# Lower parts of the in-projection's weights in the heads: from GpSimd to VectorE

### What is the reference?

```python
# D_MODEL 2048, SEQ 512, BATCH 1, 4 mLSTM heads of 256, D_FF 5632, all float32
h = rmsnorm(x, g_norm1) * (1.0 + sc1) + sh1
proj = h @ w_in                                   # 2048 x 5648: the in-projection
mq, mk, mv, mo, gpre, aq, ak, av = jnp.split(proj, cuts, axis=-1)
qk = silu(centred_depthwise_conv(concat([mq, mk]), w_conv, b_conv))
h_fwd = mlstm_chunkwise(q, k, v, li_f, lf_f)      # per head, and once more backwards
hm = head_layernorm(h_fwd + h_bwd)
m_out = sigmoid(mo) * hm * g_mlstm_out
a_out = rmsnorm(windowed_gqa(rope(aq), rope(ak), av, sink), g_attn_out)
x = x + gt1 * (concat([m_out, a_out]) @ w_out)
h = rmsnorm(x, g_norm2) * (1.0 + sc2) + sh2
x = x + gt2 * ((silu(h @ w_gate) * (h @ w_up)) @ w_down)
return rmsnorm(x, g_final)
```

### What was edited?

GpSimd no longer forms lower parts in the stage of the heads: there it only raises the variances to the power -1/2, and then waits until all lower parts of the in-projection are there. VectorE forms them instead, one per step of `body`, behind the step's modulation, combining and weighing and ahead of its layer norm, output and convolutions.

```diff
@@ gpsimd
-            def lo(s, par):
-                pool.wait_ge(whi_ok, s + 1)
-                pool.tensor_tensor(wlo[par][:], wraw[par][:], whi[par][:].bitcast(F32), ALU.subtract)\
-                    .then_inc(wlo_ok, 1)
-
-            def body(h, mixing, steps=8, last=NB):
-                for j in range(steps):
-                    if not isinstance(h, int) or 5 + 8 * h + j < last:
-                        lo(5 + 8 * h + j, (1 + j) % 2)
-                    if mixing and j == 4:
-                        pool.wait_ge(var_ok, h)
-                        pool.tensor_tensor(rs, ve, halfneg, ALU.pow).then_inc(rs_ok, 1)
-
-            pool.wait_ge(wlo_ok, 13)
+            def norm(h):
+
+                pool.wait_ge(var_ok, h)
+                pool.tensor_tensor(rs, ve, halfneg, ALU.pow).then_inc(rs_ok, 1)
+
             with pool.Fori(1, HEADS) as h:
-                body(h, True)
-            body(4, True)
-            body(5, False, steps=4)
-
+                norm(h)
+            norm(4)
+            pool.wait_ge(wlo_ok, NB)
@@ vector
+            def lower(s, par):
+
+                dve.wait_ge(whi_ok, s + 1)
+                V_.tensor_tensor(wlo[par][:], wraw[par][:], whi[par][:].bitcast(F32), ALU.subtract).then_inc(wlo_ok, 1)
+
@@ vector, body
                         combine(m, j - 1)
                     if mixing and j < 4:
                         weigh(m, j)
+                    if not isinstance(h, int) or 5 + 8 * h + j < NB:
+                        lower(5 + 8 * h + j, (1 + j) % 2)
                     if mixing and j == 5:
                         layer_norm(m)
                     if mixing and j == 6:
```

### Where does the old version spend its time?

One profiled execution on the slowest core, in us unless ns is written; L12 is line 12 of the kernel. 1 busy time (PEld: TensorE's weight loads), 2 busy tenths in 40 slices (PEclk: granted clock), 3 DMA queues, 4 the chain that ended last, 5 costly groups with the idle time before them and its releaser, 6 DMA issues.

```text
span 2426.9 us, 27227 instructions
## 1 busy us (share of the span) xinstructions
PE 2278.1 (94%) x10372; PEld 1888.2 (78%) x10372; DVE 1544.6 (64%) x1752; ACT 892.5 (37%) x1041; POOL 249.1 (10%) x89
## 2 busy tenths in 40 slices
PE   4898989899997899899999999999999799999997
PEld 4776868787885788788888888888888688888886
DVE  5667565656577557667877887788878434444443
ACT  4233222223235522354444444444444333333332
POOL 0000333333331111100000000000000000000000
PEclk7789989999998999899999999999999899999998
DMA  9843434353453168424444443444443654555452
GB/s 342 293 152 104 168 110 174 104 190 107 171 175 143 61 233 320 162 70 156 165 139 137 138 166 130 140 146 156 150 144 125 271 186 181 199 183 198 182 199 114
DMA packets 188065, 405.27 MB, mean 167 GB/s; under 512 B 9152, under 2 KB 67792, under 8 KB 172368
## 3 DMA queue, kind: packets, MB, share of 16 engines
q1 hardware_dynamic: 174960, 388.01, 45.1%
q10 hardware_dynamic: 13024, 16.13, 1.9%
HBM read 384.19 MB, written 19.92 MB: 167 GB/s over the span
## 4 chain that ended last, share of the span: by engine, by line
PE 78%; DVE 13%; issue 4%; ACT 2%; DMA 1%; SPq 1%; POOL 0%; DVEq 0%; ACTq 0%; POOLq 0%
PE ps L1712 23%; PE ps L1713 23%; PE ps L1714 23%; DVE acc L1051 2%; DVE qk L1254 2%; PE ps L1846 1%; PE ps L1767 1%; DVE acc L1284 1%; DVE qk L1251 1%; PE ps L2120 1%; PE ps L1859 1%; PE ps L1857 1%; PE ps L1961 1%; PE ps L1746 1%; DMA fr<-in_w_ada 1%
## 5 line engine op out<-in xcount | busy, mean ns | idle before, releaser
L885 ACT ACTIVATE whi<-wraw 128x1024 fp32r<-128x1024 f32 x200 | 212.1, 1061 | 261.6 <-PE ps L1714 137.2
L1712 PE MATMUL ps<-h_hi,whi 128*128 128x512 f32 x720 | 288.2, 400 | 13.9 <-DVE h_lo L1080 13.9
L1712 PE MATMUL ps<-d_hi,whi 128*128 128x512 f32 x704 | 276.7, 393 | 15.6 <-DVE d_lo L1656 8.3
L1545 DVE TENSOR_TENSOR wlo<-wraw,whi 128x1024 fp32r<-128x1024 f32 x200 | 240.8, 1221 | 76.9 <-ACT whi L885 76.9
L1713 PE MATMUL ps<-h_lo,whi 128*128 128x512 f32 x720 | 283.9, 394 | 0.0
L1714 PE MATMUL ps<-h_hi,wlo 128*128 128x512 f32 x720 | 283.3, 393 | 0.0
L1714 PE MATMUL ps<-d_hi,wlo 128*128 128x512 f32 x704 | 275.8, 392 | 0.0
L1713 PE MATMUL ps<-d_lo,whi 128*128 128x512 f32 x704 | 275.8, 392 | 0.0
L1654 DVE TENSOR_TENSOR wlo<-wraw,whi 128x2048 fp32r<-128x2048 f32 x44 | 100.8, 2291 | 267.0 <-ACT whi L950 267.0
L1712 PE MATMUL ps<-whi,sk_hi 128*128 128x512 f32 x640 | 251.8, 393 | 4.6 <-DVE u2b L1585 4.6
L1714 PE MATMUL ps<-whi,sk_lo 128*128 128x512 f32 x640 | 249.6, 390 | 0.0
(11 more groups left out here) (294 smaller groups left out, 3884.7 us busy)
## 6 DMA issues: line engine op xcount, KB each, us to landing
araw<-in_w_ada SPq DMA_DIRECT2D x64, 1024.0 KB, 5.7
wraw<-in_w_gate SPq DMA_DIRECT2D x88, 512.0 KB, 3.8
wraw<-in_w_up SPq DMA_DIRECT2D x88, 512.0 KB, 4.7
d_raw<-aT_keep SPq DMA_DIRECT2D x44, 1024.0 KB, 4.8
wraw<-in_w_down SPq DMA_DIRECT2D x44, 1024.0 KB, 7.1
wraw<-in_w_in SPq DMA_DIRECT2D x39, 1024.0 KB, 5.3
acc<-in_w_up SPq DMA_DIRECT2D x40, 512.0 KB, 5.5
fr<-in_w_ada SPq DMA_DIRECT2D x32, 512.0 KB, 7.2
```

The source lines that it names most:

```text
L885: A(EHI[e % 4], src, ACT.Copy).then_inc(uhi_ok, 1)
L1545: V_.tensor_tensor(ELO[e % 4], src, EHI[e % 4].bitcast(F32), ALU.subtract).then_inc(ulo_ok, 1)
L1712: pe.matmul(o, w_hi, m_hi, start=first, stop=False)
```

### How fast was the old version?

| what | value |
|---|---|
| median of 3 runs (lowest, highest) | 2427.79 us (2424.16, 2429.18) |
| profiled execution: its time, its span | 2428.71 us, 2426.9 us |
| TensorE (PE) busy | 2278.1 us, 94% |
| VectorE (DVE) busy | 1544.6 us, 64% |
| ScalarE (ACT) busy | 892.5 us, 37% |
| GpSimd (POOL) busy | 249.1 us, 10% |
| GpSimd's 34 lower parts in the heads (line 503) | 159.9 us, 4704 ns each |
| mean granted TensorE clock | 0.961 |

### What did the forecast say?

TensorE was taken to set the pace in the heads, waiting mainly for VectorE at the ends of heads 1 to 3. 21.6 - 5.5 + 2 - 2 = +16 us and a little for clock gave 2444 us, range 2428 to 2456.

### Faster or slower?

Run time went up by 0.8%.

| | before | changed |
|---|---|---|
| median | 2427.61 us (4 runs, 2424.16 to 2429.18) | 2446.23 us (4 runs, 2442.41 to 2448.03) |
| ratio to before | | 1.008, 95% interval 1.0067 to 1.0094 |
| span of the profiled execution | 2426.9 us | 2444.2 us |
| GpSimd busy | 249.1 us | 89.0 us |
| VectorE busy | 1544.6 us | 1552.1 us |

The change costs 18.6 us, 0.8%. VectorE took over 34 subtractions and is busy only 7.5 us longer: 34 of 2.27 us are 77 us, so some 70 us of its busy time before were not work.

What follows compares the result with a forecast made beforehand.

Steps and rivals of the forecast that it cites:

- what VectorE's order does to head 1: Head 1: lower parts behind mixing work make TensorE wait 3.2 us, three times 4.4 us and about 5.2 us, together 21.6 us.
- The lower clock: TensorE after the new waits: a lower clock adds "a little" to the sum of +16 us.
- The end of head 1: TensorE's wait there shrinks by about 5.5 us, without holds and with TensorE itself later.
- Heads 2 and 3: Two lower parts ahead of the convolutions wait for upper parts, delaying VectorE about as holds did: 1 us more each.
- The last rotations: Rotations on VectorE, no longer held up by GpSimd's subtractions, give back some 2 us.
- The way in which the time would have ended on the other side: New waits only replace head 1's end wait, all three ends shorten: most of 21.8 us goes, about 2416 us; faster 0.09.

### Why was the prediction nearly right, and which terms were off?

The forecast was 2444 us; 2446.23 us were measured. It expected 16 us and a little more, and 18.6 us came. The main step, what VectorE's order does to head 1, came as forecast; that the total came so close is in part luck, since terms that the sum had too small or had left out nearly cancel.

- **The main cause: in head 1, TensorE waits for lower parts that stand behind VectorE's mixing work.** Head 1 is 23.1 us longer, and all other stretches together are 5.8 us shorter. TensorE mixes one slot later in head 1 than in the other heads, so a slot that before needed only GpSimd's lower part now needs VectorE's combining and weighing of products that TensorE has just made. The forecast was five waits of 3.2, three times 4.4 and 5.2 us, 21.6 us; five waits of 21.3 us in all, the longest 5.3 us, were measured. With the lower parts of head 1 ahead of its mixing work, and as many subtractions on VectorE, these waits were gone and the kernel took 2418.72 us, 0.3% less than the kernel before, which took 2424.9 us beside it. With only head 1's lower parts on VectorE, 8 of the 34, and GpSimd forming the later ones, it took 2445.64 us, 0.9% more than before and so the whole loss. VectorE's load is therefore not the cause.
- **The lower clock was the term mis-sized.** The forecast put "a little" on it. In head 1 TensorE's busy time rose from 93.1 to 101.2 us, 8.1 us for the same instructions. It worked 29.1 us there at the lower of its two clock levels, 14.0 us before, by the clock records of the traces; that is about 7.5 of the 8.1 us. Behind a wait of 4.33 us, for instance, its products came every 0.43 instead of 0.23 us for about 6 us. With the waits taken away the busy time was 91.0 us. The Trainium skill, page "TensorE: Matmul & The Clock Gate", section "Wait — 56ns, not 53.3ns?", has 426.7 ns from start to start for products of 512 columns at 1.2 GHz; the 0.43 us here agree.
- **The end of head 1** was to give back 5.5 us by a shorter wait. TensorE's wait there fell from 9.5 to 5.6 us, by 3.9 us, less than forecast; another of 2.6 us for the normalised head, which the forecast did not name, vanished: 6.5 us together.
- **A gain was left out of the sum.** Ahead of head 1's mixing, GpSimd's first subtraction held VectorE up in head 0's convolution (four steps 7.52 us before, 3.11 us now), and TensorE's wait for the gate columns fell from 7.1 to 2.7 us. That the changed kernel reaches head 1's mixing 5.0 us sooner is this, for the most part. With 1.0 us more than forecast at the end of head 1 and 1.1 us more behind head 3, it nearly offsets the 8.1 us. That these cancel is the luck in the forecast.
- **Heads 2 and 3** were to lose 1 us each: they are 0.3 and 2.0 us longer. The reason given was that VectorE waits there for two upper parts ahead of the convolutions, and so loses what it gains by no longer being held up while GpSimd subtracts. It held: in head 2 such holds had cost 8.4 us, and waiting for these two upper parts and subtracting takes 8.5 us. With these two lower parts put behind the convolutions in heads 2 and 3, and all else as in the changed kernel, TensorE's waits at the ends of these heads fell from 14.2 to 1.5 us and the kernel took 2427.61 us, 2.7 us more than the 2424.9 us of the kernel before beside it.
- **The last rotations** were to give back 2 us; the stretch from the end of head 3 to the end of the kernel is 3.1 us shorter. A wait of TensorE of 2.4 us for the modulation's sum, which VectorE forms behind these rotations, is gone. It was there again, 2.4 us, in the kernel in which GpSimd forms the lower parts from head 2 on, so it goes with GpSimd's subtractions.
- **The way in which the time would have ended on the other side** was that the new waits only replace those that end the heads. They came on top: TensorE's waits at the ends of heads 1 to 3 are 19.8 us now, 21.8 us before, beside the 21.3 us of new waits.

Summed by the traces: 21.3 us new waits + 8.1 us busy time, nearly all of it lower clock, - 3.9 - 2.6 us at the end of head 1 = 22.9 of the 23.1 us by which head 1 is longer. These 23.1 us - 5.0 us ahead of it + 2.3 us in heads 2 and 3 - 3.1 us behind them are 17.3 us, the difference of the two spans.

That GpSimd's subtraction holds VectorE showed in both directions. With GpSimd idle, none of 64 convolution steps took over 755 ns; where GpSimd subtracted again, from head 2 on, three steps took 6.65 us around a subtraction of 5.02 us, one of them 4866 ns. The Trainium skill, page "SBUF — State Buffer", section "Who interferes with whom", says that a VectorE instruction with two SBUF inputs contends with a GpSimd instruction that reads SBUF. The trace agrees: these steps have two 128x512 inputs each, and the three ended 0.55 us behind GpSimd's subtraction. A step with one such input was held as well: it took 4.81 instead of 0.54 us and ended 0.3 us behind a subtraction of 4.61 us.

### What carries over to other kernels?

When work moves to an engine that runs in program order, ask of each item what now stands ahead of it in that engine's stream and whether that waits for the very engine the item feeds; if it does, the item becomes part of a loop, however short it is. Look at each pass of a loop by itself: here one pass written out ahead of the loop, with a slot less of slack, carried the whole loss, and the same items at another place in that pass made the kernel 0.3% faster than before. Add to a new wait of the matrix engine what it will lose in clock behind it: here about 7.5 us came on top of 21.3 us.

### What did the runs show that was not expected?

- The lower clock behind waits of some 4 us cost TensorE over a third of the waits again: its busy time in head 1 was 93.1 us in the kernel before, 101.2 us with five new waits of 21.3 us in all, and 91.0 us with the lower parts ahead of the mixing work and no such wait.
- The holds were large in VectorE's busy time, not in its idle time: 77 us of subtractions were added and its busy time rose by 7.5 us. A busy share of 64% before had some 70 us of standing still in it.
